# Modulation units spread differently, weight chunks split one step further ahead, and a norm's sum taken from X times the final weights

**Profile.** How to read it: one execution, slowest core, us unless ns; L and a number is a source line. 1 busy time by engine, 2 the same in 40 slices (tenths; PEclk the granted TensorE clock), 3 DMA queues, 4 the chain that set the end, 5 groups by cost and what they waited for, 6 DMA issues and landing times.

```text
span 1428.7 us, 19139 instructions
## 1 busy us (share of the span) xinstructions
PE 1367.4 (96%) x7500; PEld 1172.5 (82%) x7500; DVE 1123.3 (79%) x1644; ACT 784.2 (55%) x1125; POOL 1.4 (0%) x6
## 2 busy tenths in 40 slices
PE   6999997999989999999999999999999999999998
PEld 4988876788877888878878888878888887788886
DVE  6787667999878988688678888689889687886653
ACT  7713645666546655365456555476553646655542
POOL 0000000000000000000000000000000000000000
PEclk9999998999999999999999999999999999999999
DMA  9667444776865887956447878759779642575551
GB/s 386 240 233 247 139 152 160 267 257 242 307 267 213 301 293 285 340 186 241 161 162 259 301 292 299 291 186 333 271 288 331 213 156 74 213 256 191 190 180 56
DMA packets 62713, 337.77 MB, mean 236 GB/s; under 512 B 6928, under 2 KB 9360, under 8 KB 34208
## 3 DMA queue, kind: packets, MB, share of 16 engines
q1 hardware_dynamic: 62160, 335.35, 65.0%
q0 software_dynamic: 288, 1.05, 0.2%
q10 hardware_dynamic: 176, 0.16, 0.1%
HBM read 335.49 MB, written 1.05 MB: 236 GB/s over the span
## 4 chain that ended last, share of the span: by engine, by line
PE 80%; DVE 8%; ACT 5%; DMA 3%; issue 2%; DVEq 0%; SPq 0%; ACTq 0%
PE bank L255 78%; DMA raw<-w_stream 3%; DVE wlo L251 2%; ACT whi L244 1%; ACT rstd L547 1%; ACT T L601 1%; PE bank L518 1%; DVE SGC L676 1%; DVE mring L759 1%; DVE T L611 1%; DVE X L689 1%; PE bank L734 0%; DMA mring<-m_stream 0%; DVE XN L636 0%; ACT rl L560 0%
## 5 line engine op out<-in xcount | busy, mean ns | idle before, releaser
L255 PE MATMUL bank<-hh,whi 128*128 128x512 f32 (+1 forms) x2192 | 671.4, 367 | 4.3 <-DVE wlo L251 4.0
L251 DVE TENSOR_TENSOR wlo<-raw,whi 128x2048 fp32r<-128x2048 f32 x219 | 500.3, 2287 | 62.7 <-ACT whi L244 62.6
L255 PE MATMUL bank<-hh,wlo 128*128 128x256 f32 x1896 | 531.5, 280 | 0.0
L244 ACT ACTIVATE whi<-raw 128x2048 fp32r<-128x2048 f32 x219 | 418.4, 1915 | 168.0 <-PE bank L255 99.0
L255 PEld LDWEIGHTS bank<-hh,whi 128*128 128x128 f32 x2192 | 392.6, 189 | 81.3 <-DVE wlo L251 6.9
L255 PEld LDWEIGHTS bank<-hh,wlo 128*128 128x128 f32 x1896 | 358.7, 189 | 0.0
L255 PE MATMUL bank<-whi,hid_hi 128*128 128x512 f32 x440 | 172.2, 391 | 0.0
L255 PE MATMUL bank<-whi,hid_lo 128*128 128x512 f32 x440 | 171.3, 389 | 0.0
L255 PE MATMUL bank<-wlo,hid_hi 128*128 128x512 f32 x440 | 171.2, 389 | 0.0
L255 PE MATMUL bank<-whi,hh 128*128 128x512 f32 x480 | 160.6, 405 | 1.7 <-DVE hh L626 0.7
L759 DVE SCALAR_TENSOR_TENSOR mring<-mring,con 128x1024 f32<-128x1024 f32 x107 | 130.5, 1219 | 26.0 <-DMA mring<-m_stream 26.0
(11 more groups left out here) (299 smaller groups left out, 1257.6 us busy)
## 6 DMA issues: line engine op xcount, KB each, us to landing
raw<-w_stream SPq DMA_DIRECT2D x219, 1024.0 KB, 5.0
mring<-m_stream SPq DMA_DIRECT2D x139, 512.0 KB, 5.0
cb<-m_stream SPq DMA_DIRECT2D x53, 512.0 KB, 4.8
con<-const_d SPq DMA_DIRECT2D x1, 1472.0 KB, 14.2
XF<-xT SPq DMA_DIRECT2D x1, 1024.0 KB, 13.0
XC<-ctxT SPq DMA_DIRECT2D x1, 1024.0 KB, 8.4
y<-OUT SPq DMA_DIRECT2D x4, 256.0 KB, 2.6
cb<-c_row POOLq DMA_DIRECT2D x1, 512.0 KB, 10.2
```

Of the source, the lines that this page charges most:

```text
L244: nc.scalar.activation(w_hi(c, 0, CW), raw[:, c % RAW_SLOTS], ACT.Copy).then_inc(s_hi, 1)
L251: nc.vector.tensor_tensor(w_lo(c, 0, CW), raw[:, c % RAW_SLOTS], w_hi(c, 0, CW).bitcast(f32), ALU.subtract).then_inc(s_lo, 1)
L255: return nc.tensor.matmul(out, lhsT, rhs, start=start, stop=True, skip_group_check=True)
```

**Starting point.**

| | before |
|---|---|
| median of 3 runs | 1429.3 us (1429.27 to 1430.62) |
| profiled execution | 1430.47 us, span 1428.7 us |
| TensorE matmuls busy | 1367.4 us (96%) |
| VectorE busy | 1123.3 us (79%) |
| ScalarE busy | 784.2 us (55%) |
| mean granted TensorE clock | 0.989 |
| HBM traffic | 236 GB/s over the span |
| TensorE waiting for XN (VectorE, L636) | 23.2 us in 12 waits, longest 7.9 |
| TensorE waiting for the low part of a chunk (VectorE, L251) | 17.7 us in 7 waits, longest 10.8 |

**Computes.**

```python
def rmsnorm(x, g):
    xf = x.astype(jnp.float32)
    y = xf * lax.rsqrt(jnp.mean(xf * xf, axis=-1, keepdims=True) + EPS)
    return (y * g.astype(jnp.float32)).astype(x.dtype)
...
def first_block(...):
    ...
    mod = jax.nn.silu(c) @ w_mod[i] + b_mod[i]
    sh1, sc1, ga1, sh2, sc2, ga2 = [m[:, None, :] for m in jnp.split(mod, 6, axis=-1)]
    ...
    x = x + ga1 * y
    hx = modulate(x, g_ffn[i], sh2, sc2)
    x = x + ga2 * conv_glu(hx, f_w_up[i], f_w_conv[i], f_b_conv[i], f_w_down[i], lat_col_conv)
    return rmsnorm(x, g_final)
...
def sublayer(x, shift, scale, gate, g_pre, g_post, fn, res_weight):
    h = rmsnorm_2(x, g_pre) * (1 + scale[:, None, :]) + shift[:, None, :]
    return x + res_weight * gate[:, None, :] * rmsnorm_2(fn(h), g_post)
```

**Patch.** The three units that stood near the end of the lstm stage are gone from there, the first feed-forward part takes fewer units in its down chunks, and the parts f1 to f3 take more; the bias and gate steps move so that they find their units done. In every feed-forward part both splits of a chunk are issued one chunk further ahead, so chunk 5 is split in the step of the first tile, and the last step of a part has no split. Behind f0, the sum of squares for the second norm is taken by VectorE from X times the final weights, with the final norm's row factor put in as a scalar afterwards, in place of ScalarE's squares of the normalised rows.

```diff
--- before.py
+++ after.py
@@ -135,6 +135,7 @@
         gfin = at("gfin", 0, [P, D])
         GU = at("GU", 0, [P, 2, 2, SEQ])
         XN = at("XN", 4, [P, D])
+        XQ = at("XQ", 52, [P, D])
         khi = at("khi", 52, [P, DT, SEQ], f32r)
         klo = at("klo", 60, [P, DT, SEQ], f32r)
         OUT = at("OUT", 52, [P, DT, SEQ])
@@ -529,7 +530,7 @@
 
         ysq = [0]
 
-        OTHERS = [n for n, (kind, _, _) in enumerate(ROW_NORMS) if kind != "post"]
+        OTHERS = [n for n, (kind, _, _) in enumerate(ROW_NORMS) if kind != "post" and ROW_NORMS[n][:2] != ("pre", "f1")]
 
         def dve_half(dve, n):
 
@@ -577,7 +578,14 @@
                     act_row_rstd(act, rn("fin", stage, t), lambda h: xrow(t, h), lambda h: (s_xu, x0 + h + 1))
                     x0 += 2
                 if pre:
-                    act_row_rstd(act, rn("pre", pre, t), lambda h: xrow(t, h), lambda h: (s_xu, x0 + h + 1))
+                    if stage == "f0":
+                        m = rn("pre", pre, t)
+                        act.wait_ge(s_uu, m + 1)
+                        alink(act, nc.scalar.activation(rl[:, m:m + 1], ss[:, m, 0:1], ACT.Ln, bias=eps[:, 0:1],
+                                                        scale=uu[:, m:m + 1]))
+                        nc.scalar.activation(rr[:, m:m + 1], rl[:, m:m + 1], ACT.Exp, scale=-0.5).then_inc(s_rr, 1)
+                    else:
+                        act_row_rstd(act, rn("pre", pre, t), lambda h: xrow(t, h), lambda h: (s_xu, x0 + h + 1))
                     if t == 0 and stage in PLAIN:
                         act_scaled(act, pre, 0, (0, 1))
                         act_scaled(act, pre, 0, (4, 5))
@@ -630,10 +638,14 @@
             p = PRES.index(pre)
             n = rn("pre", pre, t)
             dve.wait_ge(s_rr, n + 1)
-            if p or t:
+            src = lambda h: xrow(t, h)
+            if pre == "f1":
+                src = lambda h: XN[:, h * 512:(h + 1) * 512]
+                link(dve, nc.vector.tensor_tensor(rr[:, n:n + 1], rr[:, n:n + 1], rr[:, n - 1:n], ALU.mult))
+            elif p or t:
                 dve.wait_ge(s_tpn, 16 * p + 8 * t)
             for h in range(2):
-                nc.vector.tensor_scalar(XN[:, h * 512:(h + 1) * 512], xrow(t, h), rr[:, n:n + 1], None,
+                nc.vector.tensor_scalar(XN[:, h * 512:(h + 1) * 512], src(h), rr[:, n:n + 1], None,
                                         ALU.mult).then_inc(s_xn, 1)
 
         def dve_kv_piece(dve, t, b):
@@ -689,14 +701,24 @@
                     nc.vector.scalar_tensor_tensor(out=xrow(t, h), in0=TW[:, h], scalar=rr[:, n:n + 1],
                                                    in1=xrow(t, h), op0=ALU.mult, op1=ALU.add).then_inc(s_xu, 1)
             if stage == "f0":
-                n = rn("fin", stage, t)
+                n, m = rn("fin", stage, t), rn("pre", "f1", t)
                 dve_half(dve, n)
+                dve.wait_ge(s_gfin, 2)
+                dve.wait_ge(s_tpn, 16 * PRES.index("f1") + 8 * t)
+                for h in range(2):
+                    dve.wait_ge(s_xu, x0 + h + 1)
+                    ins = nc.vector.tensor_tensor(XN[:, h * 512:(h + 1) * 512], xrow(t, h),
+                                                  gfin[:, h * 512:(h + 1) * 512], ALU.mult)
+                link(dve, ins)
+                link(dve, nc.vector.scalar_tensor_tensor(out=XQ[:], in0=XN[:],
+                                                         scalar=1.0, in1=XN[:], op0=ALU.mult, op1=ALU.mult,
+                                                         accum_out=ss[:, m, 0:1]))
                 dve.wait_ge(s_rr, n + 1)
-                dve.wait_ge(s_gfin, 2)
+                nc.vector.scalar_tensor_tensor(out=uu[:, m:m + 1], in0=rr[:, n:n + 1], scalar=1.0 / D,
+                                               in1=rr[:, n:n + 1], op0=ALU.mult, op1=ALU.mult).then_inc(s_uu, 1)
                 for h in range(2):
-                    nc.vector.scalar_tensor_tensor(out=xrow(t, h), in0=xrow(t, h), scalar=rr[:, n:n + 1],
-                                                   in1=gfin[:, h * 512:(h + 1) * 512], op0=ALU.mult,
-                                                   op1=ALU.mult).then_inc(s_xu, 1)
+                    nc.vector.tensor_scalar(xrow(t, h), XN[:, h * 512:(h + 1) * 512], rr[:, n:n + 1], None,
+                                            ALU.mult).then_inc(s_xu, 1)
 
         def dve_boundary(dve, stage):
 
@@ -716,7 +738,7 @@
                     dve_scaled(dve, pre, (6, 7))
                     dve_first_piece(dve, pre, 2)
                 dve_update(dve, stage, t)
-                if pre:
+                if pre and stage != "f0":
                     dve_half(dve, rn("pre", pre, t))
                 if t == 0:
                     dve_product(dve, stage, 1, 0)
@@ -913,6 +935,7 @@
                 for b in range(2):
                     act_scaled(act, "kv", 1, range(4 * b, 4 * b + 4))
             act_split(act, c0 + 4)
+            act_split(act, c0 + 5)
             if f == 0:
                 act.wait_ge(s_c2, 16)
                 nc.scalar.activation(cb2, cb2, ACT.Silu).then_inc(s_cb, 1)
@@ -926,7 +949,7 @@
                     if t >= 4:
                         act.wait_ge(s_prod, FT * f + t - 1)
                     nc.scalar.activation(GU[:, t % 2], banks[:, b:b + 2, SEQ:], ACT.Copy).then_inc(s_part, 1)
-                    act_split(act, c0 + t + 3)
+                    act_split(act, c0 + t + 4)
                     act.wait_ge(s_add, ADDS * f + t - 1)
                 if f == 0:
                     w = conv_columns(t)
@@ -938,7 +961,8 @@
                 nc.scalar.activation(hid_hi[:, t], T[:, t % 3], ACT.Copy).then_inc(s_hidhi, 1)
                 rows(t)
             for d in range(FT // 2 - 1):
-                act_split(act, c0 + FT + d + 3)
+                if d < FT // 2 - 2:
+                    act_split(act, c0 + FT + d + 4)
                 if d == 2:
                     act_gate_row(act, f"f{f}", (4, 5))
                 if d == 3 and f == 0:
@@ -951,7 +975,7 @@
 
         UP_UNITS = [[2, 1, 1, 0, 1] + [1, 0, 1, 1, 0] * 3 + [1, 0], [2, 1] + [1] * 20, [2, 1] + [1] * 20,
                     [2, 1] + [1] * 20, [0] + [1] * 8 + [0] * 13]
-        DOWN_UNITS = [[2, 1, 2, 1, 2, 1, 2, 2, 2, 0, 0]] + [[2, 1, 2, 1, 2, 1, 2, 1, 1, 0, 0]] * 3 + [[0] * 11]
+        DOWN_UNITS = [[1] * 9 + [0, 0]] + [[2] * 7 + [1, 1, 0, 0]] * 3 + [[0] * 11]
 
         def dve_ffn(dve, f, after_up=lambda t: None, after=()):
             c0, after = C_FFN[f], dict(after)
@@ -961,7 +985,7 @@
                                         ALU.subtract).then_inc(s_hid, 1)
 
             for t in range(FT):
-                for c in (2, 3, 4) if t == 0 else () if t <= 2 else (t + 2,):
+                for c in (2, 3, 4, 5) if t == 0 else () if t <= 2 else (t + 3,):
                     dve_split(dve, c0 + c)
                     if f == 3 and c < 4:
                         for b in range(2):
@@ -998,7 +1022,8 @@
                 after_up(t)
             rest(FT - 1)
             for d in range(FT // 2):
-                dve_split(dve, c0 + FT + d + 2)
+                if d < FT // 2 - 1:
+                    dve_split(dve, c0 + FT + d + 3)
                 mods(dve, DOWN_UNITS[f][d])
                 if d in after:
                     after[d]()
@@ -1549,7 +1574,6 @@
             mods(dve, 1)
             rest_head(HEADS - 1)
             dve_split(dve, c + 16)
-            mods(dve, 3)
             dve_mod_bias(dve, 24, 40)
             dve_pre_coef(dve, "f0")
             dve_split(dve, c + 17)
@@ -1571,16 +1595,16 @@
 
         def bias(dve, stage):
 
-            a, b = {0: (48, 72), 1: (72, 96), "gla": (96, 120), 2: (120, 152), 3: (160, 184), 4: (184, 200)}[stage]
+            a, b = {0: (48, 64), 1: (72, 96), "gla": (96, 112), 2: (120, 152), 3: (160, 184), 4: (184, 200)}[stage]
             dve_mod_bias(dve, a, b)
 
         def dve_swiglu(dve, f):
             stage = f"f{f}"
 
             def gates(t):
-                if (f, t) in ((0, 4), (3, 4), (4, 9)):
+                if (f, t) in ((0, 9), (1, 9), (2, 9), (3, 4), (4, 9)):
                     if f:
-                        dve_mod_bias(dve, *((152, 160) if f == 3 else (200, 208)))
+                        dve_mod_bias(dve, *{1: (64, 72), 2: (112, 120), 3: (152, 160), 4: (200, 208)}[f])
                     dve_gate_coef(dve, stage)
 
             def coefs():
@@ -1591,8 +1615,6 @@
                 if f == 2:
                     dve_pre_coef(dve, "kv")
 
-            if f in (1, 2):
-                dve_gate_coef(dve, stage)
             after = {FT // 2 - 2: coefs}
             if f == 3:
                 after.update({0: lambda: dve_angles(dve, 0), 1: lambda: dve_angles(dve, 1)})
@@ -2295,7 +2317,8 @@
                     if c >= RAW_SLOTS:
                         sp.wait_ge(s_pe, c - RAW_SLOTS + 1)
                     sp.dma_start(raw[:, c % RAW_SLOTS], w_stream[STREAM[c]]).then_inc(s_raw[c % RAW_SLOTS], 16)
```

(3 more changed lines are left out.)

**Estimate beforehand.** TensorE sets the time, busy 1367.4 of 1428.7 us, so only its 61 us of idling can be saved. Minus 5.8, 1, 2.8 and 1.2, plus 1.5, sum to minus 9.3: 1420 us, range 1416 to 1425.

**Effect.** Run time stayed within half a per cent, down by 0.32%.

| | before | after |
|---|---|---|
| median of 20 runs each | 1429.28 us (1425.12 to 1434.89) | 1424.05 us (1420.45 to 1431.32) |
| ratio, 95% interval | | 0.9968 (0.9957 to 0.9979) |
| profiled execution | 1430.47 us, span 1428.7 | 1428.68 us, span 1426.9 |
| TensorE matmuls busy | 1367.4 us | 1368.2 us |

The change gains 0.32% by the ratio, about 4.6 us, or 5.2 us by the two medians. The forecast was 9.3. The profiled execution after lies 4.6 us above the median of its kernel, so its span shows a smaller gain than the median does, and it has to be read stage by stage.

The account below looks back on a forecast made before the run.

Parts of the forecast that it names:

- the forecast's two terms for the plan: Ahead of f0, the chain starts 5.8 us earlier without three units; behind f0, VectorE's last split ends about 1.5 earlier.
- the fifth chunk: Start of f0 and f3: splitting it ahead of the first units saves TensorE's missing time, minus 2.8 and minus 1.2 us.
- the forecast's term: Start of f3, the fourth feed-forward part: the earlier split fills TensorE's missing 1.37 us, counted as minus 1.2.
- The boundary behind f0: TensorE's 3.24 us idling behind the first feed-forward part: norm swap and fewer down-stage units together give minus 1 us.
- the norm's new sum: Behind f0: two ScalarE squares go, but VectorE does more and a 0.69 us product joins the path; about 0.5 slower.
- VectorE's lighter down part: Down stage of f0: six units fewer let VectorE's last split end about 1.5 us earlier.
- The ends of f1 to f3: Ends of second to fourth parts: bias and coefficient steps now stand behind the last split, which gates them; plus 1.5 us.
- the forecast's way to a slower kernel: Seven two-unit down steps need 385 GB/s; late chunks cost three stages some 5 us each, 1435 us; held unlikely, slower 0.04.

**Why the prediction was right in its direction and wrong in its size.**

The forecast was 1420.0 us, 9.3 us less than before, within 1416 to 1425. The measured median is 1424.05 us: faster and inside the range, but with about half of the gain (4.6 us by the ratio).

**The main cause of the gain** is one wait of TensorE that went away. Three modulation units had stood on VectorE between the last chunk splits of the lstm stage, one of them waiting 2.31 us for its load, and TensorE idled 7.91 us behind them, ahead of f0. Moving them away left 2.11 us; the forecast had 5.8 us for it, and 5.8 came. With the new plan of units alone the kernel took 1422.9 us (ratio 0.9948, 0.9929 to 0.9967), 7.4 us less, where the forecast's two terms for the plan, 5.8 and 1.5, add up to 7.3. With the same plan but these three units put back (and three fewer in f0's down part, so that their number is the same), the wait was 8.0 us and the kernel took 1429.1 us (ratio 1.0001, 0.9986 to 1.0016). So this one wait is the gain, to within what these intervals (about 0.2% to either side) can tell.

**The step that failed** is the fifth chunk: the forecast took TensorE's missing 2.8 us at the start of f0 and 1.2 us at the start of f3 as time that an earlier split saves. The holes were filled, but in f0 the time was not saved. The split of chunk 5 (2.28 us, and 2.09 us of waiting for its high part) now stands on VectorE ahead of the first of the sums that it makes of the two halves of a product, one for each tile of the up part from tile 2 on; and from then on each split stands ahead of a sum that TensorE needs sooner. With everything but the deeper splits, the last sum that the down part waits for started at 346.36 us; with them, at 350.18. Nothing later takes this delay back: from sum to sum VectorE needs mostly 5.64 us with a unit and 5.25 without, in each of these kernels. TensorE is hardly slower, about 5.66 us for a tile (16 times 236 plus 118 ns, an estimate from the spacings). It began f0 5.8 us earlier and had the 2.8 us of the filled hole, and finished the up part at 347.1 us in place of 355.6, 8.5 us earlier; VectorE's sum came only 2.15 us earlier (350.18 in place of 352.33). So TensorE waited 3.79 us for the sum of tile 20. The deeper splits alone took 1427.2 us (ratio 0.9992, 0.9980 to 1.0004) and put a 3.5 us wait for that sum in the place of the 2.8 us for the chunk; with everything but the deeper splits the kernel took 1423.75 us, the same as with them within the noise. Moving seven units out of the last tiles cut the wait to 1.8 us. In f3 the 1.2 us hole was filled and no such wait came up: with the deeper splits alone f3 took 192.3 us in place of 193.5, so there the forecast's term came.

The Trainium skill, Perfetto Trace Analysis, "Optimization Strategy", says that the most-contended engine of a kernel can change from one regime to the next. The trace agrees: TensorE is 96% busy over the span, and yet from 347.1 to 350.9 us, at the end of f0's up part, it was busy 0.02 us and VectorE 3.65 of 3.80.

**What the wait cost beyond itself.** In the profiled execution the granted clock was 0.50 for 5.2 us behind the 3.79 us of idling, and 12 products were done where 25 are done in 5.3 us at 1.00: some 2.6 us more. The length of the wait does not tell whether this comes. Of two kernels that waited for chunk 5 in f0, the changed one without the deeper splits waited 3.17 us and ran its next products at 1.2 GHz (0.80, then 0.63 us for a 512-wide one), and the old one with the new plan of units waited 3.19 us and did not (0.50, then 0.39). The kernel with seven units moved waited only 1.76 us at the end of f0's up part, and was granted 0.50 for 3.1 us two products later. The Trainium skill, TensorE: Matmul & The Clock Gate, "Part 1: The HAM clock gate", has the same two levels and says that the number of slow products at a kernel's start varies from run to run. The traces agree on the levels (granted 0.50 and 1.00) and show a like difference in the middle of the kernel, between kernels.

**The boundary behind f0**: forecast minus 1, of which the norm's new sum was to cost 0.5 and VectorE's lighter down part to give 1.5. TensorE's gaps ahead of the turns of tokens 0 to 127 and 128 to 255, 3.24 and 2.89 us, became 1.65 and 3.30: minus 1.2. The norm's term held: with its edits alone they were 3.79 and 2.72, plus 0.4, and the time did not move (ratio 0.9999, 0.9983 to 1.0016). The other did less well: with the plan of units alone they were 1.47 and 2.47, minus 2.2. And the deeper splits, for which the forecast had nothing here, moved them too: alone to 1.72 and 3.10, minus 1.3, but on top of the rest of the change from 1.65 and 2.12 to 1.65 and 3.30, plus 1.2. So the step's total came out right partly by luck.

**The ends of f1 to f3**: forecast plus 1.5, since the bias and coefficient steps now follow the last split. The first gap there went from 1.09, 1.28 and 1.31 us to 1.16, 1.68 and 3.23: plus 2.4. Most of that is f3, and another cause than the one named. The turn at the end of f3 before and after, and VectorE ahead of it in the kernel after:

```profile
1123.38 0.66 PE L518 MATMUL bank<-con,XN 128*128 128x128 f32 x4 [1.31 <-DVE XN L636]
```

```profile
1122.32 0.66 PE L519 MATMUL bank<-con,XN 128*128 128x128 f32 x4 [3.23 <-DVE XN L648]
```

```profile
1103.35 1.23 DVE L781 SCALAR_TENSOR_TENSOR cb<-cb,con 128x1024 f32<-128x1024 f32 x1 [1.92 <-DMA cb<-m_stream]
...
1114.81 2.29 DVE L252 TENSOR_TENSOR wlo<-raw,whi 128x2048 fp32r<-128x2048 f32 x1 [2.31 <-ACT whi L245]
1117.02 0.18 DVE L793 TENSOR_TENSOR mod<-mod,cols 128x24 f32<-128x24 f32 x1
1117.23 0.17 DVE L797 SCALAR_TENSOR_TENSOR coef<-mod,cols 128x8 f32<-128x8 f32 x1
1117.43 0.69 DVE L688 TENSOR_TENSOR SGC<-bank,con 128x512 f32<-128x512 f32 x1
```

The two steps cost 0.4 us, but ahead of them VectorE waited 1.92 us for a unit's load and 2.31 us for a chunk whose load had taken 7.85 us. That looks like the forecast's way to a slower kernel, two units in each down step, in small: some 2 us in one stage, not 5 in each of three. The two units in each step are not enough for it: with the plan of units alone this gap was 0.86 us, with the whole change less the deeper splits 0.69 (behind a wait of 1.72 us for a chunk in the same down part). No run isolates the cause.

**The sum** with what the profile shows: minus 5.8 ahead of f0, minus 1.2 in f3, minus 2.8 plus 3.8 in f0, minus 1.2 behind f0, plus 2.4 at the ends of f1 to f3, which is minus 4.8, near the 4.6 to 5.2 measured. In the profiled execution the 2.6 us of low clock and the chance speed of the up parts (the slow one in one part more, about 2 us) come on top, and its span fell by only 1.8 us. That leaves some 1.6 us of gain in it unexplained; its mean granted clock was 0.992 against 0.989 before, so less low clock elsewhere is a candidate that was not isolated. Nor was it isolated how much the late loads of f3 weigh in the median.

**What to carry to other kernels.**

When two engines run a loop at nearly the same pace, a hole in one of them at the loop's start is not a saving of its own: carry the lead of both engines to the end of the loop and look which sum ends last there. Work that prepares something further ahead must not stand in front of work whose result is needed sooner. Side work that waits for a load belongs in the middle of a long stage, never in the last microseconds ahead of a boundary.

**What the runs showed of the hardware that was not expected.**

The alternating products of the up parts (512 columns, then 256 with the next weights) run at one of two speeds for a whole part, 230 to 232 or 235 to 237 ns from the start of a 512-wide one to the next product, both at a granted clock of 1.00. Groups of TensorE's instructions between 1270 and 1350 us, in f4, in the kernel before and in the one with the plan of units alone, which are the same instructions in this part. Columns: count, busy us, mean ns of one, idle before.

```profile
L255 PE MATMUL bank<-hh,whi 128*128 128x512 f32 x227 | 80.3, 399 | 0.0
L255 PE MATMUL bank<-hh,wlo 128*128 128x256 f32 x227 | 63.8, 281 | 0.0
```

```profile
L255 PE MATMUL bank<-hh,whi 128*128 128x512 f32 x230 | 79.8, 394 | 0.0
L255 PE MATMUL bank<-hh,wlo 128*128 128x256 f32 x230 | 63.7, 277 | 0.0
```

227 against 230 pairs in the same 80 us, and 201.1 against 198.4 us for the stage. Each of the eight profiles (the two kernels and the six experiments) shows both speeds in one or another of its five parts: f0 had the fast one in two of the eight, f4 in six, and which part has the fast one changes between kernels whose instructions there are the same. At about 2 us for each of five parts this could account for most of the spread of one kernel's runs (1425.1 to 1434.9 us before); that was not shown, as each kernel has one profile. With such a spread, single runs of these kernels can't be compared by their total. What picks the speed was not found.
